# Sparse attention of a hybrid decoder step: a prompt head and a decoded sequence worked in one step

### Which function is being tuned?

```python
def nsa_attention(q, qpos, kc, vc, fetch_sel, kw, vw, kwpos, gates):
    s_c = jnp.einsum('ntghd,nbgd->ntghb', qg, kc).astype(jnp.float32)
    p_c, _, _ = masked_softmax(s_c, cmask[None, :, None, None, :])
    o_c = jnp.einsum('ntghb,nbgd->ntghd', p_c, vc)
    ...
    ks, vs = fetch_sel(blocks)
    s_s = jnp.einsum('ntghd,ntgkd->ntghk', qg, ks).astype(jnp.float32)
    p_s, _, _ = masked_softmax(s_s, smask)
    o_s = jnp.einsum('ntghk,ntgkd->ntghd', p_s, vs)
    s_w = jnp.einsum('ntghd,nsgd->ntghs', qg, kw).astype(jnp.float32)
    p_w, _, _ = masked_softmax(s_w, wmask[None, :, None, None, :])
    o_w = jnp.einsum('ntghs,nsgd->ntghd', p_w, vw)
    g = gates.reshape(n, t, G_NSA, h // G_NSA, 3)
    o = g[..., 0:1] * o_c + g[..., 1:2] * o_s + g[..., 2:3] * o_w
    return o.reshape(n, t, h, d)
```

### What does the change do?

Prompt heads and decoded sequences now share one loop of eight unrolled steps; step s works prompt head s and sequence s. TensorE's order in a step is: transposes of the head, transposes of the sequence, outputs of the head, scores of the next head, outputs of the sequence, scores of the next sequence. The head uses the PSUM banks 0, 2, 3 and 7, the sequence 1, 4, 5 and 6; the transposes go over the scores of the same work, so each next scores wait until ScalarE has copied the transposes. The head's queries are read in place rather than copied first by ScalarE, the scratch of the two halves no longer overlaps, and the dynamic addressing of the hardware loops is gone.

```diff
...
-            def queries(i):
-                act.activation(n_q, dyn(BIG, NQ + h0 + i), ACT.Copy).then_inc(sem("nsp_q"), 1)
...
-            def step(i):
-                act.wait_ge(sem("nsp_sc"), i + (h0 + 1))
-                queries(i + 1)
-                finish(i)
-            act.wait_ge(sem("nsp_done"), h0 + 1)
-            skewed(act, H // G, lambda: queries(0), step, finish)
...
-            def step(i):
-                pe.wait_ge(sem("nsp_nm"), i + (h0 + 1))
-                scores(i + 1)
-                outputs(i)
-            skewed(pe, H // G, lambda: scores(0), step, outputs)
...
+        def nsp_rows_of(act, h):
+            act.wait_ge(sem("nsp_turned"), h + 1)
+            act.activation(n_pt[:, 0:1024], PS[:, 2:4, :].rearrange("p a c -> p (a c)"), ACT.Copy)
+            act.activation(n_pt[0:NBP, 1024:1280], PS[0:NBP, 0, 0:256], ACT.Copy).then_inc(sem("nsp_pt"), 1)
+
+        def nsp_scores(pe, h):
+            g = h // (H // G)
+            if h:
+                pe.wait_ge(sem("nsp_pt"), h)
+            for q in range(2):
+                qs = BIG[:, NQ + h, q * P:(q + 1) * P]
+                pe.matmul(PS[:, 2, q * TP:(q + 1) * TP], qs, BIG[:, KSL + g, 0:TP], start=True, stop=True)
+                pe.matmul(PS[:, 3, q * TP:(q + 1) * TP], qs, BIG[:, KWN + g, 0:TP], start=True, stop=True)
+                mm = pe.matmul(PS[:, 0, q * NBP:(q + 1) * NBP], qs, n_kc[:, g * NBP:(g + 1) * NBP], start=True, stop=True)
+            mm.then_inc(sem("nsp_sc"), 1)
+
+        def nsp_turned(pe, h):
+            pe.wait_ge(sem("nsp_p"), h + 1)
+            for b in range(2):
+                for k in range(2):
+                    for q in range(2):
+                        pe.transpose(PS[:, 2 + b, k * TP + q * P:k * TP + (q + 1) * P], n_p[:, n_parts[2 * b + q]][:, k * P:(k + 1) * P], IDENT)
+            for q in range(2):
+                mm = pe.matmul(PS[0:NBP, 0, q * P:(q + 1) * P], n_p[:, n_parts[4 + q]], IDENT, start=True, stop=True)
+            mm.then_inc(sem("nsp_turned"), 1)
+
+        def nsp_outputs(pe, h):
+            g = h // (H // G)
+            pe.wait_ge(sem("nsp_pt"), h + 1)
+            if h:
+                pe.wait_ge(sem("nsp_done"), h)
+            for b in range(2):
+                for k in range(2):
+                    pe.matmul(PS[:, 7, 0:TP], n_v[:, 2 * b + g, k * P:(k + 1) * P], n_pt[:, b * 512 + k * TP:b * 512 + (k + 1) * TP],
+                              start=(b == 0 and k == 0), stop=False)
+            pe.matmul(PS[:, 7, 0:TP], n_vc[0:NBP, g * P:(g + 1) * P], n_pt[0:NBP, 1024:1280], start=False, stop=True).then_inc(sem("nsp_o"), 1)
+
...
+        def nsp_output(dve, h):
+            dve.wait_ge(sem("nsp_o"), h + 1)
+            dve.tensor_copy(HT[:, h, 0:TP], PS[:, 7, 0:TP]).then_inc(sem("nsp_done"), 1)
...
-        (e_qb, e_sm, e_p, e_pt, e_vc, e_o) = carve([G * NS, WIN + NS, C_END, C_END, G * P, 2 * P])
+        (e_qb, e_sm, e_p, e_pt, e_vc, e_o) = carve([G * NS, WIN + NS, C_END, C_END, G * P, 2 * P], 3344)
...
-                act.activation(e_pt[:, 0:1024], PS[:, 2:4, :].rearrange("p a c -> p (a c)"), ACT.Copy)
-                act.activation(e_pt[:, 1024:C_END], PS[:, 7, 0:2 * P], ACT.Copy).then_inc(sem("nsd_pt"), 1)
+                act.activation(e_pt[:, 0:1024], PS[:, 4:6, :].rearrange("p a c -> p (a c)"), ACT.Copy)
+                act.activation(e_pt[:, 1024:C_END], PS[:, 6, 256:512], ACT.Copy).then_inc(sem("nsd_pt"), 1)
 
             act.wait_ge(sem("nsd_cmp"), 1)
-            act.activation(e_vc, PS[:, 0, 0:G * P], ACT.Copy)
+            act.activation(e_vc, PS[:, 7, 0:G * P], ACT.Copy)
+            nsp_exponentials(act, 0)
+            exponentials(0)
             for b in range(NB):
-                exponentials(b)
+                nsp_rows_of(act, b)
                 rows_of(b)
                 if b + 1 < NB:
                     last = e_p[E_WIN:P, C_C + b * NBS:C_C + (b + 1) * NBS]
                     act.activation(last, last, ACT.Copy, scale=0.0)
-
-        def nsd_pe(pe):
+                    nsp_exponentials(act, b + 1)
+                    exponentials(b + 1)
+
+        def sparse_pe(pe):
             def scores(b):
                 if b:
-                    pe.wait_ge(sem("nsd_exp"), b)
+                    pe.wait_ge(sem("nsd_pt"), b)
...
-                pe.matmul(PS[:, 7, 256:256 + NS], e_o[:, 0:P], rows, start=True, stop=False)
-                pe.matmul(PS[:, 7, 256:256 + NS], e_o[:, P:2 * P], rows, start=False, stop=True).then_inc(sem("nsd_back"), 1)
+                pe.matmul(PS[:, 1, 256:256 + NS], e_o[:, 0:P], rows, start=True, stop=False)
+                pe.matmul(PS[:, 1, 256:256 + NS], e_o[:, P:2 * P], rows, start=False, stop=True).then_inc(sem("nsd_back"), 1)
...
-                    pe.transpose(PS[:, 2 + i // 4, (i % 4) * P:(i % 4 + 1) * P], e_p[:, i * P:(i + 1) * P], IDENT)
+                    pe.transpose(PS[:, 4 + i // 4, (i % 4) * P:(i % 4 + 1) * P], e_p[:, i * P:(i + 1) * P], IDENT)
+                for i in range(2):
+                    mm = pe.transpose(PS[:, 6, 256 + i * P:256 + (i + 1) * P], e_p[:, C_N + i * P:C_N + (i + 1) * P], IDENT)
+                mm.then_inc(sem("nsd_turned"), 1)
+
+            def outputs(b):
+
+                pe.wait_ge(sem("nsd_pt"), b + 1)
                 if b:
                     pe.wait_ge(sem("nsd_done"), b)
-                for i in range(2):
-                    mm = pe.transpose(PS[:, 7, i * P:(i + 1) * P], e_p[:, C_N + i * P:C_N + (i + 1) * P], IDENT)
-                mm.then_inc(sem("nsd_turned"), 1)
-
-            def outputs(b):
-
-                pe.wait_ge(sem("nsd_pt"), b + 1)
 
...
+            nsp_scores(pe, 0)
             scores(0)
-            for b in range(NB):
-                if b + 1 < NB:
-                    scores(b + 1)
-                if b:
-                    back(b - 1)
-                turned(b)
-                outputs(b)
+            for s in range(NB):
+                nsp_turned(pe, s)
+                if s:
+                    back(s - 1)
+                turned(s)
+                nsp_outputs(pe, s)
+                if s + 1 < NB:
+                    nsp_scores(pe, s + 1)
+                outputs(s)
+                if s + 1 < NB:
+                    scores(s + 1)
             back(NB - 1)
 
-        def nsd_dve(dve, chain):
+        def sparse_dve(dve, chain):
...
             queries(0)
-            for b in range(NB):
-                dve.wait_ge(sem("nsd_sc"), b + 1)
-                if b:
-                    rates(b - 1)
-                maxima(b)
-                if b + 1 < NB:
-                    queries(b + 1)
-                if b:
-                    divided(b - 1)
-                    output(b - 1)
-            rates(NB - 1)
-            divided(NB - 1)
+            nsp_maxima(dve, chain, 0)
+            dve.wait_ge(sem("nsd_sc"), 1)
+            maxima(0)
+            queries(1)
+            nsp_probabilities(dve, chain, 0)
+            for s in range(NB):
+                if s:
+                    output(s - 1)
+                rates(s)
+                nsp_output(dve, s)
+                if s + 1 < NB:
+                    nsp_maxima(dve, chain, s + 1)
+                divided(s)
+                if s + 1 < NB:
+                    nsp_probabilities(dve, chain, s + 1)
+                    dve.wait_ge(sem("nsd_sc"), s + 2)
+                    maxima(s + 1)
+                if s + 2 < NB:
+                    queries(s + 2)
             output(NB - 1)
...
-                    for g in range(G):
-                        nsp_pe(pe, g)
+                    sparse_pe(pe)
                     after_nsp(pe)
-                    nsd_pe(pe)
```

More of the change, by code:

```diff
@@ L399, in carve @@
                 at += n
-            assert at <= 5888, at
+            assert at <= ZF, at
             return out
@@ L1763, in gate_dve @@
                         chain(ins)
-        (n_q, n_sm, n_p, n_pt) = carve([T, 1032, 1032, 1280])
+        (n_sm, n_p, n_pt) = carve([1032, 1032, 1280])
         n_mx, n_nm, n_l, n_r = (PMEM[:, 24 + i * 6:30 + i * 6] for i in range(4))
[L1769 to L1775, removed]
-            def queries(i):
-                act.activation(n_q, dyn(BIG, NQ + h0 + i), ACT.Copy).then_inc(sem("nsp_q"), 1)
[L1780 to L1788, removed]
-            def step(i):
-                act.wait_ge(sem("nsp_sc"), i + (h0 + 1))
-                queries(i + 1)
-                finish(i)
-            act.wait_ge(sem("nsp_done"), h0 + 1)
-            skewed(act, H // G, lambda: queries(0), step, finish)
@@ L1833, in nsp_dve @@
[L1833 to L1867, removed]
@@ new lines, in build, with nsp_exponentials @@
+        n_halves = [slice((b * 2 + q) * TP, (b * 2 + q + 1) * TP) for b in range(2) for q in range(2)]
+        n_parts = n_halves + [slice(1024 + q * NBP, 1024 + (q + 1) * NBP) for q in range(2)]
+        def nsp_exponentials(act, h):
+            act.wait_ge(sem("nsp_nm"), h + 1)
+            for k, c in enumerate(n_parts):
```

(82 more changed lines are left out.)

### What does the profiler show before the change?

How to read it: one execution, slowest core, us unless ns; L and a number is a source line. 1 busy time by engine, 2 the same in 40 slices (tenths; PEclk the granted TensorE clock), 3 DMA queues, 4 the chain that set the end, 5 groups by cost and what they waited for, 6 DMA issues and landing times.

```text
span 3382.7 us, 61804 instructions
## 1 busy us (share of the span) xinstructions
PE 3109.4 (92%) x23346; PEld 2958.5 (87%) x23346; DVE 1816.1 (54%) x2854; ACT 1432.7 (42%) x2008; POOL 55.9 (2%) x103
## 2 busy tenths in 40 slices
PE   7999987898899999999999996579979999999998
PEld 7999974697799999999999984359969999999998
DVE  5454544455656556565666665345555445454553
ACT  4343762356533333333343663234763333333332
POOL 0000000000000000000001000000000000000000
PEclk9999989998899999999999999779989999999999
DMA  5444447744445555455554441354444444444442
GB/s 225 163 140 156 149 171 289 288 150 178 151 166 191 175 177 195 163 196 174 180 182 151 156 153 63 122 203 149 162 151 172 161 161 161 161 161 161 161 161 102
DMA packets 100119, 569.30 MB, mean 168 GB/s; under 512 B 12099, under 2 KB 13251, under 8 KB 46003
## 3 DMA queue, kind: packets, MB, share of 16 engines
q1 hardware_dynamic: 87698, 520.02, 43.2%
q0 software_dynamic: 8864, 39.00, 3.5%
q10 hardware_dynamic: 3456, 8.91, 0.8%
HBM read 552.12 MB, written 15.76 MB: 168 GB/s over the span
## 4 chain that ended last, share of the span: by engine, by line
PE 87%; DMA 4%; ACT 3%; DVE 3%; issue 2%; SPq 1%; DVEq 0%; ACTq 0%; POOL 0%; POOLq 0%
PE ps L623 27%; PE ps L630 26%; PE ps L624 26%; DMA spare<-in_dil_v 2%; ACT arena L1783 1%; PE ps L1950 1%; PE ps L1043 0%; PE ps L1220 0%; PE ps L1238 0%; DVE x_lo L585 0%; PE ps L1962 0%; PE ps L1981 0%; DMA spare<-in_slc 0%; PE ps L1470 0%; SPq L2138 0%
## 5 line engine op out<-in xcount | busy, mean ns | idle before, releaser
L623 PE MATMUL ps<-x_hi,w_hi 128*128 128x288 f32 (+1 forms) x4560 | 1262.2, 302 | 58.0 <-DVE x_lo L585 30.9
L624 PE MATMUL ps<-x_lo,w_hi 128*128 128x288 f32 (+1 forms) x4560 | 1242.2, 298 | 0.0
L598 ACT ACTIVATE w_hi<-ring 128x1024 fp32r<-128x1024 f32 (+1 forms) x842 | 856.3, 1037 | 878.6 <-PE ps L630 872.0
L606 DVE TENSOR_TENSOR w_lo<-ring,w_hi 128x1024 fp32r<-128x1024 f32 (+1 forms) x842 | 975.0, 1199 | 51.9 <-ACT w_hi L598 51.9
L623 PEld LDWEIGHTS ps<-x_hi,w_hi 128*128 128x128 f32 x4560 | 871.1, 191 | 72.8 <-issue 51.3
L624 PEld LDWEIGHTS ps<-x_lo,w_hi 128*128 128x128 f32 x4560 | 873.8, 192 | 3.3
L630 PE MATMUL ps<-x_hi,w_lo 128*128 128x288 f32 (+1 forms) x4560 | 708.8, 297 | 2.1 <-DVE w_lo L606 2.1
L630 PEld LDWEIGHTS ps<-x_hi,w_lo 128*128 128x128 f32 x4560 | 648.2, 190 | 2.4 <-DVE w_lo L606 2.4
L623 PE MATMUL ps<-hid_hi,w_hi 128*128 128x288 f32 x2048 | 559.2, 298 | 16.0 <-DVE hid_lo L768 16.0
L624 PE MATMUL ps<-hid_lo,w_hi 128*128 128x288 f32 x2048 | 557.0, 298 | 0.0
L623 PEld LDWEIGHTS ps<-hid_hi,w_hi 128*128 128x128 f32 x2048 | 388.1, 190 | 17.8 <-issue 17.8
(11 more groups left out here) (399 smaller groups left out, 2082.6 us busy)
## 6 DMA issues: line engine op xcount, KB each, us to landing
ring<-in_mlp SPq DMA_DIRECT2D x256, 1024.0 KB, 4.8
ring<-in_ev_w_in SPq DMA_DIRECT2D x56, 1024.0 KB, 5.0
ring<-in_od_w_in SPq DMA_DIRECT2D x37, 1024.0 KB, 4.8
ring<-in_w_out SPq DMA_DIRECT2D x32, 1024.0 KB, 4.9
ring<-in_dil_k SPq DMA_DIRECT2D x32, 640.0 KB, 10.9
spare<-in_dil_v SPq DMA_DIRECT2D x32, 640.0 KB, 11.4
ring<-in_mem_w_kv SPq DMA_DIRECT2D x16, 1024.0 KB, 4.8
cmp_pages<-in_cmp POOLq DMA_DIRECT2D x64, 256.0 KB, 2.9
```

The lines of the kernel that those rows point to most:

```text
L598: act.activation(WH[:, (w.chunk + c) % CHUNKS, 0:cw], slot(w.seg, j)[:, half * CH:half * CH + cw], ACT.Copy).then_inc(w_hi, 1)
L606: dve.tensor_tensor(WL[:, (w.chunk + c) % CHUNKS, 0:cw], slot(w.seg, j)[:, half * CH:half * CH + cw], WH[:, (w.chunk + c) % CHUNKS, 0:cw]. ...
L623: pe.matmul(bank, h, hi[:, half * kc + k, 0:cols], start=(half == 0 and k == 0), stop=False)
L624: pe.matmul(bank, h, lo[:, half * kc + k, 0:cols], start=False, stop=False)
```

### What were the times without the change?

| what | value |
| --- | --- |
| median of 3 runs | 3389.63 us (3382.27 to 3391.78) |
| profiled execution, own time | 3384.35 us |
| its span in the trace | 3382.7 us |
| TensorE matmul busy | 3109.4 us, 92% |
| TensorE weight load busy | 2958.5 us, 87% |
| VectorE busy | 1816.1 us, 54% |
| ScalarE busy | 1432.7 us, 42% |
| mean DMA rate | 168 GB/s |

### What was expected?

It took TensorE's work plus a chain it cannot fill to bound a merged step of 22.7 us; eight steps (182 us) plus 11 us for filling and draining gave 193 us against 218, hence 3365 us, between 3352 and 3381.

### Did it help?

Change in run time: -1.2%.

The changed kernel takes 3345.44 us (median of 4 runs, 3338.56 to 3351.2) beside 3386.02 us for the kernel before on the same chip: the ratio is 0.9878, with a 95% interval of 0.985 to 0.9906, so it is faster by 32 to 51 us. The profiled execution took 3341.35 us, its span is 3339.3 us.

The account below looks back on a forecast made before the run.

Parts of the forecast that it names:

- The pages set the pace of the second half, and a merged step hides them: Sequences: page landings 15.3 us apart while every engine idles; a merged step, longer than that, should hide the loads.
- the order does it: TensorE's order in a step: outputs first free places about a whole step before their pages are needed, ending the wait.
- A step of about 22.7 us: One merged step of head and sequence: TensorE's work, a chain it cannot fill and handovers; eight steps make 182 us.
- 16.5 us of TensorE work: TensorE in a merged step: 7.1 us for a head and 9.4 us for a sequence.
- 4.2 us that it cannot fill: Sequence's maxima and exponentials: TensorE waits up to 6.7 us; head's transposes and gathering the earlier sequence fill perhaps 2.5.
- 2 us of handovers: Handovers in each merged step, estimated at 2 us.
- Filling and draining, 11 us on top of eight steps: Ends of the merged sparse stage: about 11 us added to the 182 us of eight steps.
- The forecast of 193 us for the stage: Whole sparse stage, first head's maxima to last selection: 193 us against 218, about 25 us less.
- the 11.7 us per head: Prompt heads before the change: 94 us divided by eight, of which TensorE works 7.1 us.
- A clock at 0.67 makes a step of 27 us: Rival: merged steps at the sequences' TensorE clock, stage 227 us, time 3399 us; chance of slower 0.06.
- 10.4, 9.4, 4.2 and 2 us: Rival's step at clock 0.67: TensorE's head work (up from 7.1) and sequence work, unfilled chain, handovers.

### Why was the prediction right in direction and wrong in size?

The forecast was 3365 us, between 3352 and 3381 us; 3345.4 us were measured, against 3386.0 us before.

**The main cause.** The gain of the stage, 219.5 to 182.5 us, is two waits that are gone; working head and sequence together brought nothing of its own. First, six of the eight sequences waited for their pages: with the sixteen later cache units left out, the kernel before ran its sequences in 103.1 us where 125.8 us were measured with them, 22.7 us less, and with the heads in one chain in 99.3 us where it was 124.2, 24.9 us less. Second, the pipeline emptied between the two hardware loops of four heads: with the eight heads written out as one chain they took 82.8 us, where 93.7 us were measured in loops, 10.9 us less (17.0 less than the 99.8 us of two other traces with the loops, where the clock granted to the heads was 0.76 and not 0.89). Both together, heads and sequences still apart, gave a stage of 181.6 us and a time of 3346.3 us, beside 182.5 us and 3345.4 us of the changed kernel. The forecast gave the whole gain to the pages; the break between the loops stood nowhere in it.

**The pages set the pace of the second half, and a merged step hides them: right.** The changed kernel's stage is the same with and without the later loads, 182.5 and 182.6 us.

**That the order does it (outputs first, so that places come free earlier): wrong.** In the changed kernel with the next scores put back ahead of the outputs the stage was 182.7 us, unmoved. In the kernel before with the outputs put ahead, and nothing else, the sequences took 142.2 us instead of 125.8: the wait for pages was gone, but each sequence's steps then ran one after the other, 17.2 us instead of 15.3. What gives the loads their time is the length of the merged step, 22.9 us. A place was refilled in 7.5 us in the kernel before (released by the outputs at 2162.7 us, four pages issued, the last landed at 2170.2 us), but TensorE had run out of other work 4.7 us after the release and stood idle for the other 2.8 us. Chain of waits of the kernel before (L1950 makes a later sequence's scores):

```profile
2166.67 3.52 DMA ring<-in_slc
2170.23 1.92 PE ps L1950 x4
```

In the changed kernel the same use comes 25.5 us after the release (2158.6 to 2184.1 us in its trace), and 21.8 us after it with the scores put back ahead of the outputs (2164.4 to 2186.2 us).

**A step of about 22.7 us: right in size, for another reason.** It measured 22.9 us, so the size is luck. The forecast built it from 16.5 us of TensorE work, 4.2 us that it cannot fill and 2 us of handovers. TensorE was busy 16.1 us of a step, but it does not bind it: for 14.8 us the chain goes through VectorE and ScalarE, which work the head and then the sequence in order, and for 8.7 us through TensorE. So merging fills idle time without shortening anything. Apart, a head takes 8.9 us and a sequence without page waits 11.8 us, together 20.7, less than a merged step; the merged stage makes up for that by filling and draining once instead of once for each half. The Trainium skill, Perfetto Trace Analysis, section "Optimization Strategy", says that interleaving regimes with different most-contended engines may improve performance. Here interleaving by itself was worth nothing: 182.6 us merged against 181.6 us apart, both without the later loads. What it did was to stretch the time in which the loads land.

**Filling and draining, 11 us on top of eight steps: the step of the sum that failed.** Eight steps of 22.9 us are 183.5 us, and the whole stage measured 182.5 us, so the term was -1 us instead of +11. The first step has no earlier outputs to make and took 18.5 us (first to second head's maxima), six took 137.7 us, and the last, with all draining, 26.4 us. The second head's maxima, chain of waits of the kernel after:

```profile
2043.38 0.69 DVE arena L1816
```

What the first step saves (4.5 us) outweighs what the last one adds (3.5 us), and the first head's scores lie ahead of the mark at which the stage begins. The 11 us had been put in without a row behind them. The forecast of 193 us for the stage lay 10.5 us above what was measured; with the term at -1 us its sum would have given about 3352 us instead of 3365 us. It could have been seen by counting from mark to mark what a head or a sequence costs inside its pipeline and what its ends cost, rather than dividing each half by eight: the 11.7 us per head were 8.5 to 9.9 us and two drains of 20.5 and 18.3 us.

**What is left over.** The forecast started from 3389.6 us; beside the changed kernel the one before had a median of 3386.0 us. With 37.0 us off, 3349 us would remain, and 3345.4 were measured. The traces of the two kernels also differ ahead of the stage, where the code is the same: it starts at 2034.2 us before and 2024.9 us after; in the six other traces the starts lie between 2023.4 and 2035.8 us. All three traces with the hardware loops lie at 2034 to 2036, the five without at 2023 to 2030. Whether these few microseconds come with the layout of the program or from run to run stays open; nothing was tried on it. Single traces hold differences of this size: the same code of the heads took 93.7 us in one and 99.8 us in two others.

**A clock at 0.67 makes a step of 27 us: wrong, as a rival.** By the forecast's own terms (10.4, 9.4, 4.2 and 2 us) such a step would be 26 us, not 27, and the stage 219 us, level with the one before. The granted clock of the merged steps was 0.71 to 0.85 of full in the mean, a mixture of its two levels of 1.2 and 2.4 GHz, and a step took 23.5 us at 0.71 and 22.4 us at 0.85. A lower clock costs so little because nearly two thirds of the chain (14.8 of 23.4 us) lie on other engines. The 0.70 of the sequences before went together with the waits for pages: without the loads it was 0.82, and TensorE's busy time for the same matmuls fell from 75.4 to 62.2 us. The Trainium skill, TensorE: Matmul & The Clock Gate, section "Loop structure matters more than you think", says that TensorE goes cold where a long wait for DMA lies between matmuls. The trace agrees, in those numbers, though waits for pages are not the only way there: with the outputs put ahead the sequences waited for no page, and their clock was 0.70 as well.

### What carries over to other kernels?

Before two pipelined loops are merged, leave the loads out of the old kernel once and join each loop's breaks once: here the two gave the whole gain (181.6 us against 182.5), and either shows what the merge can be worth. Read the price of an iteration from mark to mark inside the loop, and put fills and drains in the sum by themselves. A wait for a load goes when the distance from the release of its buffer to its use becomes longer than the load, whatever makes it longer; issuing the release earlier can cost more than the wait.

### What was not expected of the hardware?

TensorE's granted clock in the sequences rose from 0.70 to 0.82 when the later loads were left out, and their matmul busy time fell by 13.2 us with it; with the heads in one chain it rose from 0.70 to 0.87, and the busy time fell by 16.5 us. The traffic alone does not do this: in the changed kernel, which waits for no page, leaving out the same loads took the DMA share of its third step from 0.40 to 0.00 and left the granted clock at 0.71, and in no step did the clock change. So loads that come late cost more here than the rows of their waits hold: those rows put 17.3 us (9.8 + 7.5) to TensorE waiting for pages, while leaving out the loads gave 22.7 us; with the heads in one chain it was 17.5 us of waits and 24.9 us. Why the same heads ran at 0.89 in one trace and at 0.76 in two others stays open. The rows of the waits for pages, kernel before, from 2060 to 2300 us:

```profile
PE ps L1950 <- DMA spare<-in_slc: 9.8, 3, 4.3
...
PE ps L1950 <- DMA ring<-in_slc: 7.5, 3, 2.9
```
